# GpSimd instead of VectorE makes the rests of the inner hidden tiles in the up phases

## What was changed

`hidden_lo` of all groups but the last of a part is taken from VectorE's list and put into GpSimd's, behind the two DMA additions of the next group. VectorE waits for it before it overwrites `t_out`. The last group's halves stay on VectorE.

```diff
                 def hidden(g, cols=slice(0, T), made=2):
                     dve.wait_ge(act_done, ph.pair0 + 2 * g + (1 if cols.start == 0 and made == 1 else 2))
                     dve.wait_ge(h_hi_made, ph.h0 + 2 * g)
+                    dve.wait_ge(h_ready, ph.h0 + 2 * g)
                     dve.wait_ge(taken, sums_of(ph, g, 5))
...
                     gate_first(g)
-                    if g:
-                        hidden_lo(g - 1)
                     step(n + 3)
...
+            def hidden_lo(ph, g):
+                pool.wait_ge(h_hi_made, ph.h0 + 2 * g + 2)
+                room, pair = rooms[ph.f], slice(2 * g, 2 * g + 2)
+                nc.gpsimd.tensor_tensor(room.h_lo[:, pair, :], t_out[:, :, :], room.h_hi[:, pair, :], ALU.subtract).then_inc(h_ready, 2)
...
                     for g in range(1, ph.groups):
                         add_pairs(ph, g)
                         add_more(ph, g)
+                        hidden_lo(ph, g - 1)
```

## What the kernel has to compute

```python
def swiglu_ffn(x, w_in, w_out):
    gate, up = jnp.split(x @ w_in, 2, axis=-1)
    return (jax.nn.silu(gate) * up) @ w_out

# per layer (DEPTH = 2), 512 prompt tokens and 8 samples, D_MODEL = 1024, D_FF = 2816, float32
x = x + 0.5 * swiglu_ffn(rms_norm(x, norm_ffn[l, 0]), ffn_w_in[l, 0], ffn_w_out[l, 0])
x = x + mixer(rms_norm(x, norm_mix[l]))       # layer 0 convolution, layer 1 attention
x = x + 0.5 * swiglu_ffn(rms_norm(x, norm_ffn[l, 1]), ffn_w_in[l, 1], ffn_w_out[l, 1])
```

## Baseline

| what | value |
|---|---|
| median of 3 runs (lowest, highest) | 2050.07 us (2046.11, 2050.7) |
| profiled execution: own time, span | 2052.34 us, 2050.5 us |
| TensorE busy, share of the span | 1940.7 us, 95% |
| VectorE | 1431.8 us, 70% |
| ScalarE | 874.0 us, 43% |
| GpSimd | 332.7 us, 16% |
| the rest of two tiles on VectorE (L1594, 128x1040), median of one | 1232 ns |
| waits of the up products (L682) for VectorE's `w_lo` (L1418) | 24.0 us in 6 places, longest 15.5 us |
| one product of a group on TensorE | 24 matmuls, started 0.12 us apart |

### Profiler output for the unedited kernel

One profiled execution on the slowest core, in us unless ns is written; L12 is line 12 of the kernel. 1 busy time (PEld: TensorE's weight loads), 2 busy tenths in 40 slices (PEclk: granted clock), 3 DMA queues, 4 the chain that ended last, 5 costly groups with the idle time before them and its releaser, 6 DMA issues. The chain is left out here.

```text
span 2050.5 us, 36491 instructions
## 1 busy us (share of the span) xinstructions
PE 1940.7 (95%) x15236; PEld 1859.0 (91%) x15236; DVE 1431.8 (70%) x1775; ACT 874.0 (43%) x1259; POOL 332.7 (16%) x343
## 2 busy tenths in 40 slices
PE   4999999999798999999998999999988989999997
PEld 3999999888598999999998999999875789999996
DVE  6776768699857758667655847667678567667585
ACT  5433424455545425234234424334356454334242
POOL 1101011133111011011411111011431121011111
PEclk9999999999899999999998999999999999999998
DMA  9768585388448487682549677673677167686752
GB/s 272 166 174 224 137 216 129 88 160 170 96 144 194 117 222 168 189 192 78 151 150 225 165 190 190 166 191 103 183 230 247 45 152 188 168 205 152 204 142 64
DMA packets 318784, 340.71 MB, mean 166 GB/s; under 512 B 12163, under 2 KB 279812, under 8 KB 318476
## 3 DMA queue, kind: packets, MB, share of 16 engines
q1 hardware_dynamic: 275460, 216.97, 33.7%
q0 software_dynamic: 33840, 111.21, 28.8%
q10 hardware_dynamic: 9320, 10.20, 1.7%
HBM read 221.58 MB, written 7.53 MB: 112 GB/s over the span
## 5 line engine op out<-in xcount | busy, mean ns | idle before, releaser
L682 PE MATMUL ps_all<-xs_hi_low,w_hi 128*128 128x260 f32 x1848 | 530.4, 287 | 36.0 <-DVE w_lo L1418 21.3
L682 PE MATMUL ps_all<-xs_hi_low,w_lo 128*128 128x260 f32 x1848 | 529.0, 286 | 0.0
L682 PE MATMUL ps_all<-xs_lo_low,w_hi 128*128 128x260 f32 x1848 | 526.3, 285 | 0.0
L1017 ACT ACTIVATE w_hi<-raw 128x1024 fp32r<-128x1024 f32 (+1 forms) x252 | 259.1, 1029 | 390.1 <-PE ps_all L652 132.2
L1418 DVE TENSOR_TENSOR w_lo<-raw,w_hi 128x1024 fp32r<-128x1024 f32 (+1 forms) x252 | 311.7, 1237 | 129.9 <-ACT w_hi L1017 126.7
L682 PEld LDWEIGHTS ps_all<-xs_hi_low,w_hi 128*128 128x128 f32 x1848 | 354.3, 192 | 38.4 <-issue 25.7
L682 PEld LDWEIGHTS ps_all<-xs_lo_low,w_hi 128*128 128x128 f32 x1848 | 353.9, 191 | 0.2
L682 PEld LDWEIGHTS ps_all<-xs_hi_low,w_lo 128*128 128x128 f32 x1848 | 353.4, 191 | 0.0
L1017 ACT ACTIVATE w_hi<-raw_more_low 128x1024 fp32r<-128x1024 f32 x156 | 165.2, 1059 | 290.1 <-PE ps_all L682 184.0
L1418 DVE TENSOR_TENSOR w_lo<-raw_more_low,w_hi 128x1024 fp32r<-128x1024 f32 x156 | 192.0, 1231 | 118.4 <-ACT w_hi L1017 117.1
L652 PE MATMUL ps_all<-hs_hi_low,w_hi 128*128 128x260 f32 x1056 | 215.4, 284 | 2.8 <-DVE t_gate L1489 2.6
(11 more groups left out here) (254 smaller groups left out, 3612.2 us busy)
## 6 DMA issues: line engine op xcount, KB each, us to landing
raw_more_low<-w_in SPq DMA_DIRECT2D x105, 512.0 KB, 7.1
raw<-w_in SPq DMA_DIRECT2D x80, 512.0 KB, 6.0
raw_more_low<-raw_more_low POOLq DMA_DIRECT2D x72, 512.0 KB, 6.4
raw<-w_out SPq DMA_DIRECT2D x64, 512.0 KB, 4.2
raw<-raw POOLq DMA_DIRECT2D x60, 512.0 KB, 6.8
raw_more_high<-w_in SPq DMA_DIRECT2D x34, 512.0 KB, 6.9
raw<-w_out SPq DMA_DIRECT2D x32, 384.0 KB, 3.4
raw_more_high<-raw_more_high POOLq DMA_DIRECT2D x24, 512.0 KB, 6.7
```

The source lines that it names most:

```text
L682: mm = nc.tensor.matmul(ps_all[:, bank, 0:HALF], w[:, ring, j * GW + q * P:j * GW + (q + 1) * P], m, start=j == 0 and k == 0, stop=j == PA ...
L1017: nc.scalar.activation(w_hi[:, n % RING, 0:width], src, ACT.Copy).then_inc(hi_made, 1)
```

## Timing with the edit

The kernel now needs 1.7% more time.

The changed kernel took 2083.52 us (median of 4 runs, 2080.68 to 2086.9) against 2050.39 us before (median of 4): ratio 1.0167, 95% interval 1.0146 to 1.0189. It is slower by 33 us. The profiled execution has a span of 2078.9 us against 2050.5 us, so 28.4 us of the loss can be looked up in the two traces.

The account below looks back on a forecast made before the run. TensorE was taken to bound the up phases; three first and two further groups lose 3 + 7 = 10 us per block, 40 us for four, cut by a third to 26 us: 2076 us, range 2048 to 2102 us.

Parts of the forecast that it names:

- TensorE bounds the up phases: Up phases: products waited for VectorE's w_lo only 24.0 us, so taking 39 us of rests off VectorE frees 0 to 5 us.
- GpSimd's pass of 1040 columns: GpSimd's rest in the up phases: 520 columns took 1.31 us, so 1040 should take about 2.6 us.
- The pair goes out 6.6 us late: Next group's weight additions, behind the rest: issued near 89.7 us instead of 83.13; the fourth product loses about 1 us.
- a loop of 23.8 us: Further groups of up phases: addition, rounding, rest, pair, addition take 23.8 us against 20.2, losing about 3.6 us a group.
- Nothing is lost at the down phases: Down phases: the prediction gave no term for any loss there.
- The strongest way to the other side: Up phases: pairs land in 8 us, sums stay in time, last groups shorten; near 2044 us, not slower; chance of faster 0.09.

## Review

### Why the prediction was right: the late pair of additions costs, the relief of VectorE does not

The main cause of the 33 us is the order of GpSimd's list. The accumulating DMAs that add weight blocks are issued by GpSimd in program order, two of them (the pair) at the start of each group's sums. The change put the rest of a hidden tile (`hidden_lo`), and with it a wait for ScalarE, ahead of the pair for the next group: in the first part the pair went out at 71.65 us instead of 59.48 us. TensorE then waited for weights that were made from those sums. Of the 28.4 us by which the profiled span grew, 18.96 us lie in the third groups of the parts (an up phase has three or four groups), the first that use a late pair.

Two runs show it from both sides. With the pair issued ahead of the rest and all else as in the change, the kernel took 2049.85 us, no different from before (ratio 1.0006, 0.9996 to 1.0016). With the kernel before and only a wait of about that length put ahead of the pair, no pass on GpSimd, it took 2079.18 us (ratio 1.015).

Point by point:

- *TensorE bounds the up phases, so taking 39 us from VectorE frees 0 to 5 us.* Right. With those rests left out but for one column, and nobody making them, VectorE was busy 29.7 us less and the kernel took 2049.36 us (ratio 0.9996, 0.9984 to 1.0008). In the changed kernel VectorE did not even become freer (1434.8 us busy, before 1431.8): its splits ran slower beside GpSimd's pass.
- *GpSimd's pass of 1040 columns takes about 2.6 us.* Right: 2.45 us.
- *The pair goes out 6.6 us late, and the first group it hits loses about 1 us, 12 us in all.* Right in kind, too small. That lateness was read at the pair of the fourth group of the first part, but the first late pair is that of the third group. Behind the last addition of the group before, the third groups' pairs went out 6.4 to 11.9 us later than before; in the first part GpSimd stood 9.16 us for the rounded tile. The 12 third groups lost 18.96 us.
- *From there a loop of 23.8 us closes against a group's 20.2 us, so each further group loses 3.6 us, 28 us in all.* This is the term that was mis-sized. It took the slowest pair seen, 11.8 us to land. In the changed kernel the third groups' pairs took 9.2 to 11.8 us from their issue to the addition behind them, but the fourth groups' only 7.5 to 9.0 us. From the last addition of the third group to that of the fourth it took 19.1 to 20.3 us in seven of eight parts, so the loop fits into the group. In the eighth it took 24.5 us, and there the group lost 2.99 us of the 3.55 us that all eight fourth groups lost.
- *Nothing is lost at the down phases* (the sum had no term for it). Wrong: from the end of an up phase to the next part's the kernel lost 7.70 us in 8 places, where the down products waited for their weights' `w_lo` (7.8 us over the whole kernel, before 0.2). The trace shows the step: SyncE issues the first load of the down weights when a `w_lo` late in the up phase has ended. In seven of the eight parts this issue came 0.5 to 1.6 us later than TensorE's own delay explains, and TensorE lost 0.3 to 1.6 us; in the eighth it was not late, and nothing was lost. The landing of that load stayed at 3.6 to 4.0 us in the seven. With the wait alone these waits were 5.8 us, with the pair first 0.3 us, so most of it belongs to the late pair too. How much the slowed splits add is open; in the first part one that took 2.70 us stood just ahead of the late `w_lo`.
- *The strongest way to the other side: the pairs land in 8 us and all sums stay in time.* In the fourth groups the pairs did land in about 8 us, which is why these groups lost little; but in the third groups they went out late and took 9.2 us or more, and that was enough.

The direction and the mechanism were worked out rightly. That the size came near, 26 us against 33 us, was partly luck: of 12 + 28 us cut by a third, one term was too small, one far too large, and one was missing.

### What to carry to other kernels

An engine that issues DMAs is no idle engine, however low its busy share (here 16%): look at what stands behind the place where the new work goes, and what the new work waits for. Put work that waits behind the issues that are due already. And before moving work off an engine, ask what the next engine waits for: making VectorE 29.7 us less busy, at no cost elsewhere, moved nothing here.

### What the runs showed of the hardware that was not expected

VectorE's split of 128x1024, which reads two operands in SBUF, took up to 2.72 us where GpSimd's pass of 2.45 us ran beside it, against 1.22 us alone; it ended about one normal duration after GpSimd did (112.32 + 2.44 = 114.76 us, the split at 115.85 us). Each of the 32 passes slowed one split so, in the changed kernel and with the pair issued first: the split began during the pass and ended 1.08 to 1.09 us after it, whether it had begun early in the pass (2.7 us long) or late (1.9 us). VectorE's `t_gate` sums, which read one operand from PSUM, kept their 0.69 us beside the same passes. The Trainium skill, "SBUF — State Buffer", section "Who interferes with whom", says that a VectorE instruction with two SBUF inputs contends with a GpSimd instruction that reads SBUF, and one with at most one SBUF input, outside the two-port modes, does not; the trace agrees, 2.70 against 0.69 us. In the two largest groups of `w_lo` this came to 34.8 us (334.0 + 204.5 against 311.7 + 192.0 us), nearly the 39 us that the change took from VectorE. With the pair issued ahead of the rest the slowed splits (24.8 us in the same groups) cost no time that can be measured: the kernel took 2049.85 us.
